# A hybrid decoder block on eight cores: x read a second time with its channels on the partitions, in place of TensorE's transposes

## The chip, the cores and the metric

The kernel runs on all 8 cores of one Trainium2 chip as one program. The time is the device time of the slowest core, in microseconds (us); the cores do not talk to each other, and each computes 256 of the 2048 positions of the output.

## The reference

One layer of a decoder block: h = RMSNorm(x), then one wide projection of h, from which two branches are fed (a gated delta rule and a differential attention), whose outputs are gated, merged and projected back. The change touches the first lines alone:

```
def rms_norm(x, w):
    y = xf * lax.rsqrt(jnp.mean(xf * xf, axis=-1, keepdims=True) + EPS)
    return y * w
...
h = rms_norm(x, norm_w)          # x: 2048 positions x 1024 channels
proj = h @ w_in
```

## The kernel before

Every core needs keys and values of all positions ahead of its own, so each works through all 2048 positions of x as 16 tiles of 128 positions (TT = 16). The function `phase_attn_proj`, the first of the kernel, makes the normed input h and the attention's projections. Its products are f32 products in three parts: each factor is split into a high and a low half (h_hi, h_lo; w_hi, w_lo), and `split3` (lines 58 to 60) issues three matmuls for one.

A matmul contracts over the partitions, so h is needed with its channels on the partitions, while x comes with positions on the partitions. For each tile t the phase does this:

- SP loads 512 KB of x into one of 4 places of a ring (`load_x`, line 239).
- ScalarE squares it and sums each row (`x_square`, L339); VectorE turns the sum into a mean plus epsilon (`x_mean`, L414); POOL raises it to the power -1/2 (L305); VectorE multiplies the tile by it in place (`x_scale`, L418).
- TensorE transposes the scaled tile in eight 128x128 pieces into the two PSUM banks of psT (`x_transpose`, L500).
- ScalarE copies each piece out, times the norm's weight of its channel, as h_hi (`x_hi`, eight operations, L346); VectorE computes the same product less h_hi as h_lo (`x_lo`, eight operations, L426).
- TensorE multiplies h by the weights of the attention's values and of the decay's logits: 8 channel blocks, 2 halves of 260 columns, 3 matmuls each, 48 in all, into two of four PSUM banks.
- ScalarE copies the logits and half of the values out (L371, L372), VectorE the other half (`ap_v_out`, L457), and SP stores the tile (L276).

The tiles are worked in the order of the list `tiles`: 16 value tiles, 16 key tiles, 2 query tiles. h stays in the SBUF, and the phases behind (`phase_chan_delta` and further) use it. The weights of the value tiles come in 4 pieces of 512 KB, which ScalarE and VectorE split (L324, L398) before tile 0 can use them; the key weights are loaded in round 0 of SP's loop.

Each engine's program is written out by hand as a loop over the tiles, and an engine works strictly in that order. What matters here is what stands in round t of each loop:

- SP: load x(t+4); in round 12 also four loads of the convolution's taps (L262); then wait until both copies of tile t are done (`s_va`, `s_vb`), and store tile t. All loads and stores go through SP's queue.
- VectorE: x_lo(t+1), x_scale(t+2), x_mean(t+3), then wait for tile t's matmuls and copy its half out.
- ScalarE: x_hi(t+1), x_square(t+3), then wait for tile t's matmuls and copy.
- TensorE: transposes of tile t+1, wait for h_lo of tile t and for the copies of tile t-2, 48 matmuls.

Of the kernel before, what the change touches and what calls it, by code (L numbers as in the profile page):

```python
# [15 lines left out]
F32 = mybir.dt.float32  # L16
# [6 lines left out]
P = 128  # L23
# [11 lines left out]
NB = 512  # L35
# [110 lines left out]
def phase_attn_proj(nc, k, ins, h_hi, h_lo, w_in, q_s, k_s, v_s):  # L146
# [6 lines left out]
    X_RING = 4  # L153
    HQ = NB // P
    CB = NB // P
    TB = KT // CB
# [13 lines left out]
    with ExitStack() as ctx:  # L170
# [6 lines left out]
        x_ring = k.early.left[:, :].rearrange("p (i d) -> p i d", i=X_RING)  # L177

        pair = lambda i: x_ring[:, i, :].rearrange("p (b n) -> p b n", b=2)
# [4 lines left out]
        ms, rms = sb("mean_square", [P, TT]), sb("rstd", [P, TT])  # L184
        ss, rs = sb("ss", [P, 2, 2 * HEADS]), sb("rs", [P, 2, 2 * HEADS])
# [13 lines left out]
        s_xsq, s_xms, s_xrs, s_xn = sem("x_squared"), sem("x_mean_ready"), sem("x_rstd_ready"), sem("x_scaled")  # L199
        s_xtr, s_xhi, s_xlo = sem("x_transposed"), sem("h_hi_ready"), sem("h_lo_ready")  # L200
# [20 lines left out]
        def _(sp):  # L221
# [26 lines left out]
            load_x(3)  # L248
# [6 lines left out]
            for n, (cat, t) in enumerate(tiles):  # L255
                if cat == V_ and t + X_RING < TT:
                    load_x(t + X_RING)
                if n == TT - X_RING:

                    with nc.allow_non_contiguous_dma(reason="convolution taps, once"):  # L260
                        for j in range(TAPS):
                            sp.dma_start(k.taps[:, :, j], k.conv_w[j].rearrange("(c p) -> p c", p=P)).then_inc(s_taps, 16)  # L262
                if cat < Q_ and n == first_of[cat]:
                    load_w(cat + 1)
                if n == first_of[Q_] - 1:
                    sp.wait_ge(s_wlo, Q_ * PIECES + 2)
                    for i in range(RAWS_FIRST):
                        load_chan(i)
                if n == first_of[Q_] + 1:
                    sp.wait_ge(s_wlo, 3 * PIECES)  # L270
                    for i in range(RAWS_FIRST, len(CHAN_FIRST)):
                        load_chan(i)
                if cat == V_:
                    sp.wait_ge(s_va, n + 1)
                    sp.wait_ge(s_vb, n + 1)
                    sp.dma_start(v_s[t * P:(t + 1) * P, :], v_out[:, n % 2]).then_inc(s_vst[n % 2], 16)  # L276
                else:
                    m = order[n]
# [11 lines left out]
        def _(pool):  # L290
# [24 lines left out]
        def _(act):  # L315
# [35 lines left out]
            act.wait_ge(s_norm, 16)  # L351
# [3 lines left out]
            split_w(V_, range(2, 3))  # L355
            x_hi(1)
            split_w(V_, range(3, PIECES))
# [35 lines left out]
        def _(dve):  # L393
# [22 lines left out]
            def x_scale(t):  # L416
                dve.wait_ge(s_xrs, t + 1)
                nc.vector.tensor_scalar(x_ring[:, t % X_RING, :], x_ring[:, t % X_RING, :], rms[:, t:t + 1], None, ALU.mult).then_inc(s_xn, 1)  # L418

            def x_lo(t):  # L420
                for b in range(TB):
                    dve.wait_ge(s_xhi, t * TB + b + 1)
                    for i in range(CB):
                        c = b * CB + i
                        h = h_hi[t // HQ][:, c, t % HQ * P:(t % HQ + 1) * P].bitcast(F32)
                        last = nc.vector.scalar_tensor_tensor(h_lo[t // HQ][:, c, t % HQ * P:(t % HQ + 1) * P], psT[:, b, i * P:(i + 1) * P],  # L426
                                                              k.norm_w[:, c:c + 1], h, ALU.mult, ALU.subtract)
                    last.then_inc(s_xlo, 1)

            x_mean(0)  # L430
            x_scale(0)
            dve.wait_ge(s_norm, 16)
            x_lo(0)
            split_w(V_, range(0, 2))
            x_mean(1)
            x_scale(1)
            split_w(V_, range(2, 3))
            x_lo(1)
            split_w(V_, range(3, PIECES))
            x_mean(2)  # L440
            for n, (cat, t) in enumerate(tiles):
# [41 lines left out]
        def _(pe):  # L483
# [9 lines left out]
            def x_transpose(t):  # L493
                pe.wait_ge(s_xn, t + 1)
                for b in range(TB):
                    if t:
                        pe.wait_ge(s_xlo, (t - 1) * TB + b + 1)
                    for i in range(CB):
                        c = b * CB + i
                        last = nc.tensor.transpose(psT[:, b, i * P:(i + 1) * P], x_ring[:, t % X_RING, c * P:(c + 1) * P], k.ident[:, :])  # L500
                    last.then_inc(s_xtr, 1)

            pe.wait_ge(s_made, 3)
            x_transpose(0)
            for n, (cat, t) in enumerate(tiles):
                rows = slice(t % HQ * P, (t % HQ + 1) * P)
                if cat == V_:
                    if 0 < t < TT - 1:
                        x_transpose(t + 1)
                    pe.wait_ge(s_xlo, (t + 1) * TB)  # L510
# [8 lines left out]
                for c in range(KT):  # L519
# [12 lines left out]
                    if n == 0 and c + 1 == 2 * PIECE:  # L532
                        x_transpose(1)
# [1806 lines left out]
```

## Time and profile before

| what | us |
|---|---|
| median of 3 runs (lowest, highest) | 832.76 (831.11, 835.83) |
| the profiled execution | 832.06 |
| its span, slowest core (core 3) | 830.3 |
| spans of the cores | 817.1 to 830.3 |
| TensorE busy in the span | 753.6 (91%) |
| VectorE, ScalarE, POOL busy | 515.4, 387.2, 150.0 |
| DMA, mean over the span | 140 GB/s |

The span runs from the first to the last instruction of a core; the execution's own time has 1.8 us around it. In the views, PE is TensorE's matmuls, DVE VectorE, ACT ScalarE, SPq a DMA as SP issues it (its duration is the issue, not the transfer). Matmul records overlap, as they are pipelined: their pace is read from their starts. "Landing" is the time from a DMA's issue to its arrival.

### The profile page before, as it was taken

The page shows a single profiled execution, that of the slowest core. Times are in us where ns is not written, and L with a number is a line of the kernel's source. Part 1 is how long each engine was busy: PE and PEld are TensorE (multiplying, and loading weights), DVE is VectorE, ACT ScalarE, POOL GpSimd, SP SyncE. Part 2 cuts the span into 40 slices and gives each one's busy share as a digit, 9 for nine tenths or more (in the row PEclk, how much of TensorE's full clock was granted, in tenths as well). Part 3 has the DMA queues.
Part 4 walks back from the last instruction along what each step waited for, and adds up shares of the span by engine and source line. Part 5 has one row for each costly group of instructions (what it writes and reads, how often), then busy time and mean ns, then how long its engine had stood idle before and what let it go on. Part 6 is the DMA issues. An engine that isn't in the chain of part 4 may idle for free. (4 is left out here: it accounts for less than half of the span.)

```text
span 830.3 us, 14357 instructions; the slowest of 8 cores (817.1 to 830.3 us)
## 1 busy us (share of the span) xinstructions
PE 753.6 (91%) x5490; PEld 656.6 (79%) x5490; DVE 515.4 (62%) x1088; ACT 387.2 (47%) x790; POOL 150.0 (18%) x154
## 2 busy tenths in 40 slices
PE   4899999999959999998999989997988779997788
PEld 3899997888848888877888888996988646776766
DVE  3545543433443757699999976871344559999751
ACT  4555532322323687766323264434424457775530
POOL 1100001552320442444000401100030200001320
PEclk9999999999989999999999989997998969999899
DMA  7644324323263344444324688989989163172531
GB/s 201 206 117 126 115 41 124 92 77 102 77 146 83 101 135 122 117 125 127 110 72 123 174 246 216 265 213 219 229 203 256 52 171 103 52 248 70 203 102 51
DMA packets 156633, 116.51 MB, mean 140 GB/s; under 512 B 24722, under 2 KB 134290, under 8 KB 156562
## 3 DMA queue, kind: packets, MB, share of 16 engines
q1 hardware_dynamic: 156564, 115.59, 50.9%
q8 instruction: 44, 0.72, 0.4%
q14 instruction: 25, 0.20, 0.1%
HBM read 79.38 MB, written 35.13 MB: 138 GB/s over the span
## 5 line engine op out<-in xcount | busy, mean ns | idle before, releaser
L58 PE MATMUL ap_ps<-ap_w_hi,h_hi 128*128 128x260 f32 (+1 forms) x400 | 134.0, 335 | 10.6 <-DVE ap_w_lo L398 9.2
L60 PE MATMUL ap_ps<-ap_w_hi,h_lo 128*128 128x260 f32 (+1 forms) x400 | 131.2, 328 | 0.0
L59 PE MATMUL ap_ps<-ap_w_lo,h_hi 128*128 128x260 f32 (+1 forms) x400 | 130.6, 327 | 0.0
L58 PE MATMUL cd_ps<-h_hi,kv_hi 128*128 128x512 f32 x256 | 104.6, 409 | 3.1 <-DVEq L1299 3.1
L60 PE MATMUL cd_ps<-h_hi,kv_lo 128*128 128x512 f32 x256 | 101.1, 395 | 0.0
L59 PE MATMUL cd_ps<-h_lo,kv_hi 128*128 128x512 f32 x256 | 100.7, 393 | 0.0
L58 PEld LDWEIGHTS ap_ps<-ap_w_hi,h_hi 128*128 128x128 f32 x400 | 77.1, 193 | 17.4 <-DVE ap_w_lo L398 5.9
L1173 DVE SCALAR_TENSOR_TENSOR cd_acc<-cd_ps,taps,cd_acc 128x512 f32<-128x512 f32 (+2 forms) x96 | 71.8, 748 | 20.3 <-ACT cd_acc L989 17.9
L60 PEld LDWEIGHTS ap_ps<-ap_w_hi,h_lo 128*128 128x128 f32 x400 | 76.9, 192 | 6.4
L59 PEld LDWEIGHTS ap_ps<-ap_w_lo,h_hi 128*128 128x128 f32 x400 | 77.0, 192 | 5.9
L1010 ACT ACTIVATE cd_silu<-cd_acc 128x512 f32<-128x512 f32 (+1 forms) x36 | 22.0, 610 | 85.1 <-DVE cd_acc L1173 85.1
L58 PEld LDWEIGHTS cd_ps<-h_hi,kv_hi 128*128 128x128 f32 x256 | 48.6, 190 | 12.3 <-DVEq L1299 3.5
L60 PEld LDWEIGHTS cd_ps<-h_hi,kv_lo 128*128 128x128 f32 x256 | 48.3, 189 | 10.7
L59 PEld LDWEIGHTS cd_ps<-h_lo,kv_hi 128*128 128x128 f32 x256 | 48.6, 190 | 9.1
L58 PE MATMUL cd_ps_own<-h_hi,kv_hi 128*128 128x256 f32 (+1 forms) x152 | 49.0, 322 | 2.5 <-DVE kv_lo L1149 2.5
L377 ACT ACTIVATE early_left<-ap_ps 128x512 f32<-128x512 f32 x18 | 10.8, 598 | 79.6 <-PE ap_ps L60 76.5
L426 DVE SCALAR_TENSOR_TENSOR h_lo<-ap_psT,norm_w_sb,h_hi 128x128 fp32r<-128x128 f32 x128 | 34.7, 344 | 21.0 <-ACT h_hi L346 21.0
L310 POOL TENSOR_TENSOR ap_rs<-ap_ss,minus_half 128x8 f32<-128x8 f32 x18 | 29.5, 1637 | 96.7 <-DVE ap_ss L465 96.7
L897 POOL TENSOR_TENSOR cd_rs<-cd_ss,minus_half 128x4 f32<-128x4 f32 (+1 forms) x20 | 19.8, 992 | 144.7 <-DVE cd_ss L1184 107.2
L1149 DVE TENSOR_TENSOR kv_lo<-w_stage,kv_hi 128x1024 fp32r<-128x1024 f32 x29 | 35.3, 1217 | 15.9 <-ACT kv_hi L989 15.9
L59 PE MATMUL cd_ps_own<-h_lo,kv_hi 128*128 128x256 f32 (+1 forms) x152 | 45.1, 297 | 0.0
L60 PE MATMUL cd_ps_own<-h_hi,kv_lo 128*128 128x256 f32 (+1 forms) x152 | 45.1, 296 | 0.0
(283 smaller groups left out, 1804.0 us busy)
## 6 DMA issues: line engine op xcount, KB each, us to landing
w_stage<-in_w_in SPq DMA_DIRECT2D x52, 512.0 KB, 7.1
early_left<-in_x SPq DMA_DIRECT2D x16, 512.0 KB, 5.3
k_s<-early_left SPq DMA_DIRECT2D x32, 256.0 KB, 2.8
a_s<-cd_out_t SPq DMA_DIRECT2D x32, 256.0 KB, 2.9
early_keys<-k_s SPq DMA_DIRECT2D x24, 256.0 KB, 7.1
v_s<-ap_v_out SPq DMA_DIRECT2D x16, 256.0 KB, 2.8
kt_s<-cd_KT_u SPq DMA_DIRECT2D x16, 256.0 KB, 2.1
lt_s<-cd_LT_u SPq DMA_DIRECT2D x16, 256.0 KB, 2.4
```

Of the source, the lines that this page charges most:

```text
L58: nc.tensor.matmul(out, w_hi, x_hi, start=first, stop=False)
L59: nc.tensor.matmul(out, w_hi, x_lo, start=False, stop=False)
L60: return nc.tensor.matmul(out, w_lo, x_hi, start=False, stop=last)
L310: nc.gpsimd.tensor_tensor(rs[:, m % 2], ss[:, m % 2], k.minus_half[:, 0:2 * HEADS], ALU.pow).then_inc(s_rs, 1)
L377: nc.scalar.activation(sq[:, m % 2], ps[:, n % RING, :], ACT.Square).then_inc(s_sq, 1)
L426: last = nc.vector.scalar_tensor_tensor(h_lo[t // HQ][:, c, t % HQ * P:(t % HQ + 1) * P], psT[:, b, i * P:(i + 1) * P], k.norm_w[:, c:c + ...
L897: nc.gpsimd.tensor_tensor(rs[:, m % 2, 0:b], ss[:, m % 2, 0:b], k.minus_half[:, 0:b], ALU.pow).then_inc(s_rs, 1)
L1010: nc.scalar.activation(silu[:, v % 2, 0:turn.width], acc[:, v % 2, 0:turn.width], ACT.Silu).then_inc(s_silu, 1)
L1149: nc.vector.tensor_tensor(lo, w_raw[:, p % RAW], hi.bitcast(F32), ALU.subtract).then_inc(s_wlo, 1)
L1173: nc.vector.scalar_tensor_tensor(part, bank(turn, back, start), tap(back), part, ALU.mult, ALU.add).then_inc(s_conv, 1)
```

## The change

The host hands x over a second time as `x_turned`, tile by tile with channels on the partitions: [16, 128, 8, 128], 512 KB a tile. The buffer that held 4 tiles of x now holds 2 of x (still needed for the squares) and 2 of the turned x. POOL multiplies the identity by the reciprocal roots of a tile (one column, a number for each position), which puts them on a diagonal; one product of a 128x128 matrix of ones with it on TensorE (`x_spread`) puts the root of each position on all partitions, in PSUM. VectorE multiplies each of the eight channel blocks of the turned tile by it and by the norm's weight, in place (`x_scale`); ScalarE copies the whole as h_hi in one operation, and VectorE subtracts in one operation for h_lo. The loops of VectorE and ScalarE keep their order; in SP's loop round t now loads x(t+3) and turned tile t+2.

```
-    X_RING = 4
+    X_RING = 2
...
-        x_ring = k.early.left[:, :].rearrange("p (i d) -> p i d", i=X_RING)
+        left = k.early.left[:, :].rearrange("p (i d) -> p i d", i=2 * X_RING)
+        x_ring = left[:, 0:X_RING, :]
+        xt_ring = left[:, X_RING:, :].rearrange("p i (c t) -> p i c t", c=KT)
...
+        diag, ones = sb("diag", [P, 2, P]), sb("ones", [P, P])
...
             def load_x(t):
                 if t >= X_RING:
-                    sp.wait_ge(s_xtr, (t - X_RING + 1) * TB)
+                    sp.wait_ge(s_xsq, t - X_RING + 1)
                 sp.dma_start(x_ring[:, t % X_RING, :], ins["x"][t * P:(t + 1) * P, :]).then_inc(s_x[t % X_RING], 16)
+
+            def load_xt(t):
+                if t >= X_RING:
+                    sp.wait_ge(s_xlo, t - X_RING + 1)
+                sp.dma_start(xt_ring[:, t % X_RING], ins["x_turned"][t]).then_inc(s_xt[t % X_RING], 16)
 
             load_x(0)
...
+            load_xt(0)
             load_w(V_, range(0, 2))
             load_x(1)
-            load_w(V_, range(2, PIECES))
+            load_w(V_, range(2, 3))
+            load_xt(1)
+            load_w(V_, range(3, PIECES))
             load_x(2)
-            load_x(3)
             decay.sync(sp)
...
             for n, (cat, t) in enumerate(tiles):
-                if cat == V_ and t + X_RING < TT:
-                    load_x(t + X_RING)
-                if n == TT - X_RING:
+                if cat == V_ and t + 3 < TT:
+                    load_x(t + 3)
+                if cat == V_ and t + 2 < TT:
+                    load_xt(t + 2)
+                if n == TT - 4:
...
+            nc.gpsimd.memset(ones[:, :], 1.0).then_inc(s_made, 1)
             decay.pool_masks(pool)
             for t in range(TT):
                 pool.wait_ge(s_xms, t + 1)
                 nc.gpsimd.tensor_tensor(rms[:, t:t + 1], ms[:, t:t + 1], k.minus_half[:, 0:1], ALU.pow).then_inc(s_xrs, 1)
+                pool.wait_ge(s_xrs, t + 1)
+                if t >= 2:
+                    pool.wait_ge(s_xb, t - 1)
+                nc.gpsimd.tensor_scalar(diag[:, t % 2], k.ident[:, :], rms[:, t:t + 1], None, ALU.mult).then_inc(s_xd, 1)
...
             def x_hi(t):
-                for b in range(TB):
-                    act.wait_ge(s_xtr, t * TB + b + 1)
-                    for i in range(CB):
-                        c = b * CB + i
-                        last = nc.scalar.activation(h_hi[t // HQ][:, c, t % HQ * P:(t % HQ + 1) * P], psT[:, b, i * P:(i + 1) * P], ACT.Copy,
-                                                    scale=k.norm_w[:, c:c + 1])
-                    last.then_inc(s_xhi, 1)
+                act.wait_ge(s_xn, t + 1)
+                nc.scalar.activation(h_hi[t // HQ][:, :, t % HQ * P:(t % HQ + 1) * P], xt_ring[:, t % X_RING], ACT.Copy).then_inc(s_xhi, 1)
...
             def x_scale(t):
-                dve.wait_ge(s_xrs, t + 1)
-                nc.vector.tensor_scalar(x_ring[:, t % X_RING, :], x_ring[:, t % X_RING, :], rms[:, t:t + 1], None, ALU.mult).then_inc(s_xn, 1)
+                dve.wait_ge(s_xt[t % X_RING], (t // X_RING + 1) * 16)
+                dve.wait_ge(s_xb, t + 1)
+                for c in range(KT):
+                    x = xt_ring[:, t % X_RING, c, :]
+                    last = nc.vector.scalar_tensor_tensor(x, x, k.norm_w[:, c:c + 1], psT[:, t % 2, 0:P], ALU.mult, ALU.mult)
+                last.then_inc(s_xn, 1)
 
             def x_lo(t):
...
+                dve.wait_ge(s_xhi, t + 1)
+                h = slice(t % HQ * P, (t % HQ + 1) * P)
+                nc.vector.tensor_tensor(h_lo[t // HQ][:, :, h], xt_ring[:, t % X_RING], h_hi[t // HQ][:, :, h].bitcast(F32), ALU.subtract).then_inc(s_xlo, 1)
...
-            def x_transpose(t):
...
+            def x_spread(t):
+                pe.wait_ge(s_xd, t + 1)
+                if t >= 2:
+                    pe.wait_ge(s_xn, t - 1)
+                nc.tensor.matmul(psT[:, t % 2, 0:P], ones[:, :], diag[:, t % 2], start=True, stop=True).then_inc(s_xb, 1)
...
-                    if 0 < t < TT - 1:
-                        x_transpose(t + 1)
-                    pe.wait_ge(s_xlo, (t + 1) * TB)
+                    pe.wait_ge(s_xlo, t + 1)
...
-                    if n == 0 and c + 1 == 2 * PIECE:
-                        x_transpose(1)
+                    if n == 0 and c == 1:
+                        x_spread(1)
+                    if cat == V_ and c == (KT - 1 if t == 0 else 2) and t + 2 < TT:
+                        x_spread(t + 2)
```

The host's part: `turned = tokens.reshape(TT, P, KT, P).transpose(0, 3, 2, 1)`, made contiguous.

## Rows read from the trace of the kernel before

**Rows 1.** List of cores: span and mean granted clock

```profile
core 1: 829.9 us, clock 0.967
...
core 3: 830.3 us, clock 0.965
```

**Rows 2.** By stage: length, busy PE, PEld, DVE, ACT, POOL; clock, DMA share, GB/s

```profile
20.00:26.00 6.00, 3.29 (x27) 3.08 (x26) 4.19 (x12) 5.22 (x13) 0.55 (x1) 0.98 0.89 240
26.00:29.00 3.00, 3.00 (x16) 3.00 (x16) 1.03 (x4) 2.24 (x10) 0.55 (x1) 0.50 0.94 276
29.00:30.00 1.00, 1.00 (x9) 1.00 (x9) 1.00 (x6) 1.00 (x3) 0.00 (x0) 0.90 1.09 393
40.00:101.00 61.00, 61.00 (x519) 61.00 (x518) 30.34 (x101) 33.41 (x110) 4.94 (x9) 1.00 0.41 119
```

**Rows 3.** Groups by line, 40 to 101 us: busy, mean ns | idle before, releaser

```profile
L58 PE MATMUL ap_ps<-ap_w_hi,h_hi 128*128 128x260 f32 x147 | 42.3, 288 | 0.0
```

**Rows 4.** Timeline of one steady tile, core 3: start us, us, engine, line

```profile
60.88 0.43 DVE L457 COPY ap_v_out<-ap_ps 128x260 f32<-128x260 f32 x1 [2.11 <-PE ap_ps L60]
...
61.39 0.33 SPq L276 DMA_DIRECT2D v_s<-ap_v_out  x1
...
61.76 0.44 SPq L239 DMA_DIRECT2D early_left<-in_x  x1
...
62.51 2.17 DVE L426 SCALAR_TENSOR_TENSOR h_lo<-ap_psT,norm_w_sb,h_hi 128x128 fp32r<-128x128 f32 x8 [1.19 <-ACT h_hi L346]
...
64.59 0.74 DVE L418 TENSOR_SCALAR early_left<-early_left,ap_rstd 128x1024 f32<-128x1024 f32 x1
...
65.25 0.15 DVE L414 TENSOR_SCALAR ap_mean_square<-ap_mean_square 128x1 f32<-128x1 f32 x1
...
68.00 0.33 SPq L276 DMA_DIRECT2D v_s<-ap_v_out  x1
```

**Rows 5.** Timeline of TensorE at the decay sums

```profile
157.49 0.39 PE L142 MATMUL ap_ps_decay<-tok_g,gt 128*128 128x64 f32 x2
157.72 0.39 PE L142 MATMUL ap_ps_decay<-tok_g,dc_ones 128*128 128x64 f32 x2
```

**Rows 6.** Timeline at the end of the value tiles: a weight split

```profile
121.92 1.06 ACT L324 ACTIVATE ap_w_hi<-w_stage 128x1024 fp32r<-128x1024 f32 x1 [1.04 <-PE ap_ps L60]
...
123.01 1.23 DVE L398 TENSOR_TENSOR ap_w_lo<-w_stage,ap_w_hi 128x1024 fp32r<-128x1024 f32 x1 [2.16 <-ACT ap_w_hi L324]
```

**Rows 7.** Loads of x from 40 to 101 us, on cores 3, 1, 5

```profile
DMA to landing us min/median/max: 4.7/5.2/5.5
...
DMA to landing us min/median/max: 5.0/5.5/6.0
...
DMA to landing us min/median/max: 3.6/4.0/4.8
```

**Rows 8.** Timeline: tap loads on SP, and the first key tile

```profile
101.46 6.50 SPq L262 DMA_DIRECT2D taps<-in_conv_w  x4
...
127.55 0.47 PE L58 MATMUL ap_ps<-ap_w_hi,h_hi 128*128 128x512 f32 x1 [1.42 <-ACT ap_v_out L372]
```

**Rows 9.** Timeline of the start: last weight split, its matmul, first store

```profile
21.91 1.12 ACT L324 ACTIVATE ap_w_hi<-w_stage 128x1040 fp32r<-128x1040 f32 x1
...
24.43 0.39 PE L58 MATMUL ap_ps<-ap_w_hi,h_hi 128*128 128x260 f32 x1 [2.71 <-DVE ap_w_lo L398]
...
26.89 0.34 SPq L276 DMA_DIRECT2D v_s<-ap_v_out  x1
```

**Rows 10.** Timeline: matmuls at a granted clock of 0.50 and of 1.00

```profile
28.05 0.42 PE L59 MATMUL ap_ps<-ap_w_lo,h_hi 128*128 128x260 f32 x1
28.26 0.42 PE L60 MATMUL ap_ps<-ap_w_hi,h_lo 128*128 128x260 f32 x1
...
62.04 0.28 PE L59 MATMUL ap_ps<-ap_w_lo,h_hi 128*128 128x260 f32 x1
62.16 0.28 PE L60 MATMUL ap_ps<-ap_w_hi,h_lo 128*128 128x260 f32 x1
```

More of the change, by code:

```diff
@@ L146, in phase_attn_proj @@
 def phase_attn_proj(nc, k, ins, h_hi, h_lo, w_in, q_s, k_s, v_s):
-    X_RING = 4
+    X_RING = 2
     HQ = NB // P
-    CB = NB // P
-    TB = KT // CB
     PIECE = 2
@@ L176, in phase_attn_proj @@
         w_hi, w_lo = sb("w_hi", [P, KT, VW], F32R), sb("w_lo", [P, KT, VW], F32R)
-        x_ring = k.early.left[:, :].rearrange("p (i d) -> p i d", i=X_RING)
-        pair = lambda i: x_ring[:, i, :].rearrange("p (b n) -> p b n", b=2)
+        left = k.early.left[:, :].rearrange("p (i d) -> p i d", i=2 * X_RING)
+        x_ring = left[:, 0:X_RING, :]
+        xt_ring = left[:, X_RING:, :].rearrange("p i (c t) -> p i c t", c=KT)
+        pair = lambda i: left[:, i, :].rearrange("p (b n) -> p b n", b=2)
         sq, kn = pair(0), pair(1)
@@ L198, in phase_attn_proj @@
         s_x, s_taps = [sem(f"x{i}_loaded") for i in range(X_RING)], sem("taps_loaded")
-        s_xsq, s_xms, s_xrs, s_xn = sem("x_squared"), sem("x_mean_ready"), sem("x_rstd_ready"), sem("x_scaled")
-        s_xtr, s_xhi, s_xlo = sem("x_transposed"), sem("h_hi_ready"), sem("h_lo_ready")
+        s_xt = [sem(f"x_transposed{i}_loaded") for i in range(X_RING)]
+        s_xsq, s_xms, s_xrs, s_xd = sem("x_squared"), sem("x_mean_ready"), sem("x_rstd_ready"), sem("x_rstd_on_diagonal")
+        s_xb, s_xn = sem("x_rstd_on_all_partitions"), sem("x_scaled")
+        s_xhi, s_xlo = sem("h_hi_ready"), sem("h_lo_ready")
         s_chi, s_clo = sem("first_weights_hi"), sem("first_weights_lo")
@@ L341, in x_hi @@
             def x_hi(t):
-                for b in range(TB):
-                    act.wait_ge(s_xtr, t * TB + b + 1)
-                    for i in range(CB):
-                        c = b * CB + i
-                        last = nc.scalar.activation(h_hi[t // HQ][:, c, t % HQ * P:(t % HQ + 1) * P], psT[:, b, i * P:(i + 1) * P], ACT.Copy,
-                                                    scale=k.norm_w[:, c:c + 1])
-                    last.then_inc(s_xhi, 1)
+                act.wait_ge(s_xn, t + 1)
+                nc.scalar.activation(h_hi[t // HQ][:, :, t % HQ * P:(t % HQ + 1) * P], xt_ring[:, t % X_RING], ACT.Copy).then_inc(s_xhi, 1)
             x_square(0)
-            act.wait_ge(s_norm, 16)
             x_hi(0)
@@ L354, in _ @@
             x_square(1)
-            split_w(V_, range(2, 3))
+            split_w(V_, range(2, PIECES))
             x_hi(1)
-            split_w(V_, range(3, PIECES))
             x_square(2)
@@ L416, in x_scale @@
             def x_scale(t):
-                dve.wait_ge(s_xrs, t + 1)
-                nc.vector.tensor_scalar(x_ring[:, t % X_RING, :], x_ring[:, t % X_RING, :], rms[:, t:t + 1], None, ALU.mult).then_inc(s_xn, 1)
-            def x_lo(t):
[L421 to L428, printed above, removed]
+                dve.wait_ge(s_xt[t % X_RING], (t // X_RING + 1) * 16)
[4 more added lines that the diff above has]
+                last.then_inc(s_xn, 1)
+            def x_lo(t):
+                dve.wait_ge(s_xhi, t + 1)
+                h = slice(t % HQ * P, (t % HQ + 1) * P)
+                nc.vector.tensor_tensor(h_lo[t // HQ][:, :, h], xt_ring[:, t % X_RING], h_hi[t // HQ][:, :, h].bitcast(F32), ALU.subtract).then_inc(s_xlo, 1)
             x_mean(0)
+            dve.wait_ge(s_norm, 16)
             x_scale(0)
-            dve.wait_ge(s_norm, 16)
             x_lo(0)
@@ L435, in _ @@
             x_mean(1)
+            split_w(V_, range(2, 3))
             x_scale(1)
-            split_w(V_, range(2, 3))
-            x_lo(1)
             split_w(V_, range(3, PIECES))
             x_mean(2)
+            x_lo(1)
             for n, (cat, t) in enumerate(tiles):
@@ L491, in transpose @@
                 last.then_inc(s_tr, 1)
-            def x_transpose(t):
[L494 to L504, printed above, removed]
+            def x_spread(t):
[3 more added lines that the diff above has]
+                nc.tensor.matmul(psT[:, t % 2, 0:P], ones[:, :], diag[:, t % 2], start=True, stop=True).then_inc(s_xb, 1)
+            pe.wait_ge(s_made, 4)
+            x_spread(0)
             for n, (cat, t) in enumerate(tiles):
@@ L2332 @@
         key_bias[:, :ahead] = NEG
-        per_core.append({"x": tokens, "key_bias": key_bias, **shared})
+        turned = _np.ascontiguousarray(tokens.reshape(TT, P, KT, P).transpose(0, 3, 2, 1))
+        per_core.append({"x": tokens, "x_turned": turned, "key_bias": key_bias, **shared})
     ins = {name: nc.dram_tensor("in_" + name, a.shape, _mybir.dt.from_np(a.dtype), kind="ExternalInput").ap()
```

## The prediction

> **What bounds the kernel now.** The first view is the list of cores. Cores 1 and 3 end within 0.4 us of each other at 829.9 and 830.3 us [rows 1]; the metric is the slowest core, so what the change costs on cores 1 and 3 is what counts. I work on core 3 and correct for core 1 at the end.
>
> The second view is busy time by stage. From 40 to 101 us, in the middle of the value tiles, TensorE is busy 61.00 of 61.00 us at a granted clock of 1.00, while VectorE is busy 30.34 us, ScalarE 33.41 us and the DMA engines 0.41 of the time [rows 2]. By line, the first matmul of each three has no idle time ahead of it in the whole stretch, 147 times [rows 3]: nothing keeps TensorE waiting, a DMA least of all. So this stage is set by TensorE, one tile every 6.61 us: the store of one value tile is issued at 61.39 us and the next at 68.00 us [rows 4]. Of this the transposes are 8 of 56 matmul slots, 6.61 x 8/56 = 0.94 us. That is the prize the change goes for. The same rows show the order that matters below: at 60.88 us both copies of a finished tile start, and 0.08 us after VectorE's copy ends (61.31) SP issues the store, and 0.37 us later the next load of x.
>
> **What the change removes and adds, priced.** TensorE: the 8 transposes (0.94 us) go, one product with ones comes. An f32 matmul that is no transpose leaves two matmul records for each instruction: the group of a decay sum has x2, and two of them start 0.23 us apart [rows 5]. Those have 64 columns; 128 columns cost between 0.23 and twice that, and I take 0.25, as eight transposes of 128 columns take 0.94. TensorE alone would then do a tile in 6.61 - 0.94 + 0.25 = 5.9 us.
>
> VectorE: before, 8 small operations of h_lo in 2.17 us, the scale of x 0.74, the mean 0.15, the copy 0.43 [rows 4]. After, 8 operations of the same form (one operand in PSUM, 128x128) make the scaled tile, 2.17 us, and one wide subtraction makes h_lo, which I price by the weight split, 1.23 us for a tile of about the same size [rows 6]. That is 4.0 us instead of 3.5. ScalarE: 8 activations become one wide copy, 1.06 us by the weight split [rows 6]. POOL gets one small operation more; it is busy 4.94 of 61 us [rows 2], and its work for a tile is due a round later: nothing. Counted as busy time the change is a gain on TensorE and bearable everywhere else. DMA: 512 KB more per tile, 1.31 MB instead of 0.79 MB; at the 119 GB/s of 41% [rows 2] the engines would be at 0.41 x 1.31/0.79 x 6.61/5.9 = 76%. Enough in the mean, so the question is when each load is issued and who waits for it.
>
> **The wait that the change adds.** The ring for x has 2 places instead of 4, and SP issues the load of turned tile t+2 in round t of its loop, behind the wait for both copies of tile t-1. VectorE scales turned tile t+2 also in its round t, ahead of the copy of tile t. So there is a circle: copy of tile t-1 on VectorE, store and two loads issued by SP, landing of turned tile t+2, eight scaling operations, the mean, copy of tile t. No work of TensorE lies in it. Before, the load that SP issued in round t was for x(t+4) and its first user came in round t+1, a whole tile later. One turn of the new circle on core 3:
> copy ends to store issued 0.08; store to x load 0.37; the x load lands 5.2 after its issue (median of 9 in the stage [rows 7]); the turned load is issued 0.44 behind it (x's issue time [rows 4]) and queued behind its bytes, so it lands when another 512 KB have come. At the fastest stretch of reads (393 GB/s) that is 1.3 us, at the stretch with the full queue at 240 GB/s [rows 2] 2.2 us; I take 1.6, nearer the fast end, because the queue is otherwise empty in this stage. Then scaling, mean and copy 2.17 + 0.15 + 0.43 less their overlap = 2.65. Sum 0.08 + 0.37 + 5.2 + 1.6 + 2.65 = **9.9 us a tile** instead of 6.61. SP issues three DMAs in a turn, some 1.3 us, and is not late. The four tap loads hold SP for 6.50 us [rows 8] in the round of tile 12; that is within a turn of 9.9, and costs nothing or a microsecond.
>
> The x load has a circle of its own, through ScalarE's square and copy. It has neither the 1.6 us of the second load nor the eight scalings, and lies inside the other.
>
> The Trainium skill ("DMA: Bandwidth & Descriptors", section "Rules for kernel authors") says to issue a transfer early and to wait for it late, so that its fixed part is covered; the change does the reverse for both loads. By the fit in its section "Anatomy of one DMA — SWDGE (gpsimd) path" (2.0 us plus the bytes at 436 GB/s) the two loads together would land after 4.4 us, an estimate from the page, and the whole would come to some 845 us; the trace does not agree, as 512 KB alone take 5.2 us. (C) below is what is left of it.
>
> **Sum over the stage (core 3).** Start: the queue is full from the beginning (240 GB/s at 0.89 [rows 2]), and the two turned tiles go ahead of the last piece of value weights. That piece's split starts at 21.91 us without waiting for it and its matmuls at 24.43 [rows 9], so it had landed by 21.9. Two loads more at 1.3 to 2.2 us each, say 3.4 together, put it at 25.3; ScalarE's split 1.1 and VectorE's 1.2 give 27.6; the last matmuls of tile 0 take 1.9 as now (24.43 to 26.89 less the copy's 0.43 and 0.08), giving 29.5. Only then comes the product for tile 2 (0.25), and VectorE must do its eight scalings (2.17) ahead of the copy of tile 0: the first store is issued at about 32.5 us instead of 26.89 [rows 9], 5.6 later. Bounds 30 and 34. Then 13 turns (turned tiles 3 to 15) at 9.9 = 128.7, to 161.2. Behind the last turn: x_hi 1.1, x_lo 1.2 and 0.1, then tile 15 on TensorE, 5.85 at the full clock or up to 7.5 with part of it at the lower one, say 6.7: 170.3. Before, tile 15 ended at 127.55 - 1.42 = 126.1 us [rows 8]; the key tiles follow it in the same way in both. Difference **+44.2 us**, core 3 at 874.5. On core 1 the loads take 5.5 us [rows 7], 13 x 0.3 = 3.9 us more: 829.9 + 44.2 + 3.9 = 878.0, so core 1 becomes the slowest. Core 5 with 4.0 us would get 13 x 1.2 = 16 us less. The profiled execution took 832.06 us, 1.8 more than its span, and the median of the runs is 0.7 above it: 878.0 + 1.8 + 0.7 = **880 us**.
>
> **TensorE's clock.** With 9.9 us a tile and 5.9 us of work, TensorE pauses 4 us in each. Once in this phase the trace shows such a pause: matmuls idle 2.71 us up to 24.43 [rows 9], and the granted clock was 0.50 from 26 to 29 us, 16 matmuls in 3.00 us instead of some 25 [rows 2]. So a part of each tile will run at 1.2 GHz. There matmuls start 0.215 us apart instead of 0.12 us [rows 10]; 16 or 17 of them at that pace make the tile 7.5 us, still inside the turn, and that costs nothing as long as the circle is longer.
>
> **The rivals.**
> (A) The circle through the turned load, as above: 880 us, chance 0.66.
> (B) The clock stays low for whole tiles, and TensorE sets the pace after all: 48 x 0.215 us [rows 10] and 0.4 for the product are 10.7 us a tile, 0.8 above A on core 3 and 0.5 on core 1, where 13 x 0.5 = 6.5: 887 us. For it: the pause comes in every tile. Against: a tile wholly at the low clock leaves no pause, and at 29 us the clock came back while matmuls ran without one. Chance 0.08. The Trainium skill ("TensorE: Matmul & The Clock Gate", section "HAM oscillation — how this bites in real kernels") describes a kernel in which every burst behind a wait for a DMA starts at the low clock; by it B and A differ only in how much of the tile is caught.
> (C) The two loads overlap, and the turned tile lands 4.5 us after its own issue, little later than x alone does. A turn is 0.08 + 0.81 + 4.5 + 2.65 = 8.0 us, 13 x 1.9 = 24 less: 856 us. For it: the read alone moves far fewer bytes per second than the 393 GB/s seen. Chance 0.13.
> (D) The reads get slower together, as 2/3 more bytes come from each core at once: 1.5 us more a turn, 900 us. Chance 0.09.
> (E) Faster: the circle does not bind and TensorE stays the bound. This needs the turned tile to land within 5.9 - 0.89 - 2.65 = 2.4 us of its issue for the whole gain, 3.1 us to break even with 6.61. Then 14 tiles save 0.7 us each, the start costs about 3, and the time is 826 us. Against it: the shortest landing of any load of this size in the stage is 3.6 us [rows 7]; at this landing the circle is not even as short as now. For it: only a misreading of the order in SP's loop. Chance 0.04.
> (F) That the product with ones costs what the transposes did: it would take 0.94 us, four times the decay sums' records. It would change nothing in A, where TensorE pauses, so it has no share of its own.
>
> **How the numbers follow.** The likeliest case gives 880 us. With landings between the row's extremes (4.7 to 6.0 us [rows 7]), the step behind them between 1.3 and 2.2 and the start between 30 and 34, A itself runs from 866 to 895. C and D widen the range to 853 and 901. What a measurement of this kernel can tell from no change is about 0.5%, 4.2 us. Slower by more: A to D, 0.96. Faster by more: most of E, 0.03. Within: 0.01.
>
> **What would show it.** In the profile after: stores of value tiles 9.9 us apart on core 3; VectorE's scaling waiting some 3 us a tile for the DMA of the turned tile; the matmuls idle 2 to 4 us a tile with the granted clock well below 1 from 30 to 160 us; the first store at 32 us; tile 15 ending at 170 us and the key tiles and all later stages of the same length as before, only shifted; the cores' spans spread by their landing times. The prediction is wrong if scaling waits for TensorE or ScalarE and not for a DMA, or if the stores are less than 7 us apart.

## The result, and the profile after

The changed kernel takes 863.82 us (median of 4 runs, 861.82 to 868.74), the kernel before, in the same comparison, 833.75 us (831.11 to 835.83). The ratio is 1.0371, 95% interval 1.0317 to 1.0425: slower by some 30 us. The forecast was 880 us, between 853 and 901. In some executions the cores of one die (0 to 3, or 4 to 7) run at a lower granted clock and take some per cent longer: the ratios here leave those out, the medians do not, and three of the four executions of the last experiment, e10, are of that kind.

The list of cores after (span and mean granted clock):

```profile
core 0: 861.6 us, clock 0.956
core 1: 849.2 us, clock 0.960
core 2: 855.2 us, clock 0.960
core 3: 843.3 us, clock 0.962
```

Against [rows 1] two things are new. Core 3, slowest before at 830.3 us, is only 13.0 us later, while core 0 is the slowest at 861.6 us. Within each pair of neighbours one core is 12 to 14 us behind the other, and in this execution it is the other one than in the profile before. That is not to be put down to the change: which core of a pair is behind differs from execution to execution of one kernel, and in the four executions of the changed kernel the slowest was core 0, 6, 3 and 5.

The value tiles on core 3, busy time by stage (the order of columns is that of [rows 2]):

```profile
32.00:154.00 122.00, 101.28 (x733) 98.58 (x732) 53.16 (x147) 36.67 (x69) 14.83 (x26) 0.90 0.44 142
```

TensorE is busy 101.28 of 122 us at a granted clock of 0.90, where [rows 2] had 1.00 from 40 to 101 us. VectorE is busy 53.16 of 122 us: no engine is full. One turn of a tile, in order of time:

```profile
49.30 0.33 SPq L288 DMA_DIRECT2D v_s<-ap_v_out  x1
...
49.67 0.43 SPq L242 DMA_DIRECT2D early_left<-in_x  x1
...
50.14 0.44 SPq L247 DMA_DIRECT2D early_left<-in_x_turned  x1
...
50.30 0.49 PE L506 MATMUL ap_psT<-ap_diag,ap_ones 128*128 128x128 f32 x2 [0.47 <-POOL ap_diag L322]
...
53.62 1.06 ACT L356 ACTIVATE ap_squares<-early_left 128x1024 bf16<-128x1024 f32 x1 [3.70 <-DMA early_left<-in_x]
...
54.92 2.15 DVE L431 SCALAR_TENSOR_TENSOR early_left<-early_left,norm_w_sb,ap_psT 128x128 f32<-128x128 f32 x8 [3.75 <-DMA early_left<-in_x_turned]
...
57.00 0.14 DVE L424 TENSOR_SCALAR ap_mean_square<-ap_mean_square 128x1 f32<-128x1 f32 x1
57.06 0.42 DVE L466 COPY ap_v_out<-ap_ps 128x260 f32<-128x260 f32 x1
...
57.55 0.33 SPq L288 DMA_DIRECT2D v_s<-ap_v_out  x1
```

Read it as a circle. SP issues the store at 49.30, the load of x at 49.67, that of the turned tile at 50.14. ScalarE's square starts when x is there (53.62), VectorE's scaling when the turned tile is there (54.92, after 3.75 us in which it waits for that DMA alone). Mean and copy follow at 57.00 and 57.06, and the copy's end releases the next store at 57.55. That is 8.25 us, and no matmul stands in it. The bracket on each line says the same: the copy, which in [rows 4] waited 2.11 us for TensorE, waits for nothing. The product with ones for the tile that is scaled at 54.92 stands at 50.30: the root was on all partitions some 4 us before the turned tile came.

The landing of x and of the turned tile on core 3 (minimum, median, maximum of 35 to 140 us), and the longest waits of 32 to 154 us (total, times, longest):

```profile
DMA to landing us min/median/max: 3.6/4.1/5.5
...
DMA to landing us min/median/max: 4.6/4.9/6.6
```

```profile
DVE early_left L431 <- DMA early_left<-in_x_turned: 55.9, 13, 5.6
ACT ap_squares L356 <- DMA early_left<-in_x: 47.5, 12, 5.3
...
PE ap_psT L506 <- POOL ap_diag L322: 19.7, 11, 3.9
```

The x load lands after 4.1 us where [rows 7] had 5.2. The turned tile lands 4.9 us after its own issue, so 4.9 + 0.48 - 4.1 = 1.3 us behind x. VectorE waited 55.9 us for it in 13 turns.

The start and the end of the stage on core 3, against [rows 9] and [rows 8]:

```profile
22.76 1.07 ACT L341 ACTIVATE ap_w_hi<-w_stage 128x1040 fp32r<-128x1040 f32 x1 [3.96 <-DMA w_stage<-in_w_in]
...
25.16 0.39 PE L58 MATMUL ap_ps<-ap_w_hi,h_hi 128*128 128x260 f32 x1 [1.83 <-DVE ap_w_lo L408]
...
26.09 1.47 POOL L318 TENSOR_TENSOR ap_rstd<-ap_mean_square,minus_half 128x1 f32<-128x1 f32 x1 [7.96 <-DVE ap_mean_square L424]
...
28.32 0.80 PE L506 MATMUL ap_psT<-ap_diag,ap_ones 128*128 128x128 f32 x2 [0.50 <-POOL ap_diag L322]
...
29.23 2.15 DVE L431 SCALAR_TENSOR_TENSOR early_left<-early_left,norm_w_sb,ap_psT 128x128 f32<-128x128 f32 x8 [2.09 <-PE ap_psT L506]
...
31.87 0.34 SPq L288 DMA_DIRECT2D v_s<-ap_v_out  x1
```

```profile
155.68 0.47 PE L58 MATMUL ap_ps<-ap_w_hi,h_hi 128*128 128x512 f32 x1 [1.42 <-ACT ap_v_out L382]
```

The first store comes at 31.87 us (26.89 before) and the first key tile at 155.68 us (127.55 before): 28.1 us are lost in the value tiles. On the eight cores the 13 turns are 8.5 to 9.1 us on average (start of the copy of tile 13 less that of tile 0, over 13), 8.83 in the mean of the cores, against 6.70 before. On core 3 nine of them take 8.1 to 8.6 us; the other four, of 9.2 to 10.1, are those in which a load lands late or is issued behind the tap loads.

### The profile page after: what moved, and what is told of

It reads as the page before. It is cut to its first block and busy times, and to the rows that moved or that the text cites. A ratio compares the mean times of both kernels' runs of the same rounds, so it can differ in the third digit from the quotient of the medians.

```text
span 861.6 us, 14113 instructions; the slowest of 8 cores (843.3 to 861.6 us)
## 1 busy us (share of the span) xinstructions
PE 755.2 (88%) x5394; PEld 656.1 (76%) x5394; DVE 522.7 (61%) x1088; ACT 368.9 (43%) x678; POOL 161.4 (19%) x171
## 5 line engine op out<-in xcount | busy, mean ns | idle before, releaser
L58 PE MATMUL ap_ps<-ap_w_hi,h_hi 128*128 128x260 f32 (+1 forms) x400 | 139.6, 349 | 13.3 <-DVE ap_w_lo L408 11.9
L60 PE MATMUL ap_ps<-ap_w_hi,h_lo 128*128 128x260 f32 (+1 forms) x400 | 136.1, 340 | 0.0
L59 PE MATMUL ap_ps<-ap_w_lo,h_hi 128*128 128x260 f32 (+1 forms) x400 | 135.9, 340 | 0.0
L58 PEld LDWEIGHTS ap_ps<-ap_w_hi,h_hi 128*128 128x128 f32 x400 | 82.9, 207 | 20.0 <-issue 7.3
L60 PEld LDWEIGHTS ap_ps<-ap_w_hi,h_lo 128*128 128x128 f32 x400 | 82.3, 206 | 6.4
L59 PEld LDWEIGHTS ap_ps<-ap_w_lo,h_hi 128*128 128x128 f32 x400 | 82.7, 207 | 5.9
L431 DVE SCALAR_TENSOR_TENSOR early_left<-early_left,norm_w_sb,ap_psT 128x128 f32<-128x128 f32 x128 | 34.5, 343 | 66.9 <-DMA early_left<-in_x_turned 66.9
```

Source lines behind the costliest of these rows:

```text
L58: nc.tensor.matmul(out, w_hi, x_hi, start=first, stop=False)
L59: nc.tensor.matmul(out, w_hi, x_lo, start=False, stop=False)
L60: return nc.tensor.matmul(out, w_lo, x_hi, start=False, stop=last)
L431: last = nc.vector.scalar_tensor_tensor(x, x, k.norm_w[:, c:c + 1], psT[:, t % 2, 0:P], ALU.mult, ALU.mult)
```

## The experiments

Theory 1 is the circle of the prediction. Rival 2 is the 8 MB more of reads. Rival 3 is the length of the chain from the mean over the root, the diagonal and the product to the scaling. "Turn" is the average just defined, as mean of the eight cores, and "stage end" the mean start of VectorE's last value copy (126.8 us before, 157.1 us after).

| kernel | turn us | stage end us | median us | ratio to before (95%) |
|---|---|---|---|---|
| before | 6.70 | 126.8 | | 1 |
| after | 8.83 | 157.1 | 863.82 | 1.0371 (1.0317 to 1.0425) |
| e1 both loads early | 6.45 | 125.9 | 835.64 | 1.0039 (0.9990 to 1.0088) |
| e2 x early | 7.68 | 140.8 | 848.18 | 1.0198 (1.0099 to 1.0297) |
| e3 turned early | 6.83 | 129.7 | 836.93 | 1.0055 (1.0006 to 1.0104) |
| e4 turned first | 8.14 | 146.6 | 855.26 | 1.0294 (1.0195 to 1.0393) |
| e5 copy first | 6.82 | 132.7 | 840.86 | 1.0118 (1.0095 to 1.0141) |
| e6 key weights late | 6.46 | 127.2 | 840.22 | 1.0114 (1.0057 to 1.0172) |
| e7 all three | 6.32 | 123.0 | 830.18 | 0.9998 (0.9965 to 1.0031) |
| e8 product four times | 8.76 | 157.8 | 861.41 | 1.0393 (1.0323 to 1.0464) |
| e9 one piece a round | 5.98 | 119.6 | 831.05 | 0.9925 (0.9893 to 0.9956) |
| e10 e9 and product four times | 6.66 | 129.0 | 849.96 | none |

Medians of different comparisons stand on different chips; the ratios are each to the kernel before on the same chip.

### e1: both loads one round earlier

```
             for n, (cat, t) in enumerate(tiles):
-                if cat == V_ and t + 3 < TT:
-                    load_x(t + 3)
-                if cat == V_ and t + 2 < TT:
-                    load_xt(t + 2)
+                if n == 0:
+                    load_x(3)
+                if n == 0:
+                    load_xt(2)
...
                     load_w(cat + 1)
+                if cat == V_ and t + 4 < TT:
+                    load_x(t + 4)
+                if cat == V_ and t + 3 < TT:
+                    load_xt(t + 3)
```

> SP issues both loads one round earlier (x(t+4) and turned tile t+3 in round t), ahead of its wait for the copies of tile t; the rings, the bytes and all other engines are as in the changed kernel. Theory 1 (the circle copy, store, load of the turned tile, landing, scaling, copy sets the pace): the circle is cut, TensorE does a value tile in 5.9 us again, the 13 turns of 8.8 to 9.1 us become 5.9, some 38 us less, and the time is about 826 us (820 to 834), below the kernel before. Rival 2 (the 8 MB more of reads slow the stage): same bytes in the stage, so no gain, 855 to 870. Rival 3 (the chain mean, root, diagonal, product, scaling is too long and keeps TensorE waiting): it stays, so at most 10 us less, 850 to 864.

The turn falls from 8.83 to 6.45 us and the 30 us are gone. The bytes are the same, so rival 2 falls; the chain of rival 3 is the same, and it falls too. But 826 us were expected, at most 834, and 835.64 came: no different from the kernel before, and not the gain that was forecast. SP and VectorE on core 5, in order of time:

```profile
26.34 0.78 SPq L247 DMA_DIRECT2D early_left<-in_x_turned  x1
...
39.56 2.16 DVE L435 SCALAR_TENSOR_TENSOR early_left<-early_left,norm_w_sb,ap_psT 128x128 f32<-128x128 f32 x8 [5.45 <-DMA early_left<-in_x_turned]
...
42.19 0.33 SPq L292 DMA_DIRECT2D v_s<-ap_v_out  x1
...
61.30 0.33 SPq L292 DMA_DIRECT2D v_s<-ap_v_out  x1
...
67.28 0.33 SPq L292 DMA_DIRECT2D v_s<-ap_v_out  x1
...
103.93 5.06 SPq L274 DMA_DIRECT2D taps<-in_conv_w  x4
109.03 2.50 SPq L247 DMA_DIRECT2D early_left<-in_x_turned  x1
111.64 0.38 SPq L292 DMA_DIRECT2D v_s<-ap_v_out  x1
```

From 61.30 to 67.28 us a steady tile takes 5.98 us, 0.63 less than in [rows 4]. Two other places give it back. Turned tile 3, issued at 26.34 us behind the key weights' 2 MB, is used at 39.56, 13.2 us later, of which VectorE waits 5.45; and in round 12 I had put the last turned tile (109.03) behind the tap loads (103.93), so the next store came 8.5 us after the one of 103.18.

### e2, e3, e4: one load at a time, and their order

e2 and e3 move only one of the two loads; e4 keeps both in their round and swaps them:

```
                 # e2
-                if cat == V_ and t + 3 < TT:
-                    load_x(t + 3)
+                if n == 0:
+                    load_x(3)
                 if cat == V_ and t + 2 < TT:
                     load_xt(t + 2)
...
+                if cat == V_ and t + 4 < TT:
+                    load_x(t + 4)
                 # e3
                 if cat == V_ and t + 3 < TT:
                     load_x(t + 3)
-                if cat == V_ and t + 2 < TT:
-                    load_xt(t + 2)
+                if n == 0:
+                    load_xt(2)
...
+                if cat == V_ and t + 3 < TT:
+                    load_xt(t + 3)
                 # e4
+                if cat == V_ and t + 2 < TT:
+                    load_xt(t + 2)
                 if cat == V_ and t + 3 < TT:
                     load_x(t + 3)
-                if cat == V_ and t + 2 < TT:
-                    load_xt(t + 2)
```

> Only x is loaded a round earlier (x(t+4) in round t); the turned tile is loaded as in the changed kernel. Theory 1: the circle through the turned tile stays whole, 859 to 868 us. If instead the x load and ScalarE's square were the circle that binds: about 830. Rival 2: no change. Rival 3: the square and so the mean come earlier, up to 10 us less.

> Only the turned tile is loaded a round earlier (t+3 in round t); x(t+3) is loaded as in the changed kernel. Theory 1: the circle through the turned tile is cut and the shorter one through x and ScalarE's square is left: 0.08 + 0.37 + 4.1 + 1.25 + 0.5 = 6.3 us a turn instead of 8.8 to 9.1, some 34 us less, 827 to 840 us, and ScalarE still waits for the DMA of x in each tile. Rival 2: no change. Rival 3: at most 10 us less.

> In each round SP issues the load of the turned tile ahead of that of x; nothing else differs from the changed kernel. Theory 1: the turned tile lands sooner by x's issue (0.48) and by the time that x's 512 KB take (0.3 to 1.3), so each of 13 turns gets 0.8 to 1.8 us shorter, until x's own circle binds: 842 to 855 us. Rivals 2 and 3: no change, 860 to 868.

e3 came as expected in its time, 836.93 us, if with a turn of 6.83 us and not 6.3. Here no engine's order and no load of x is moved, only the turned tile, so this run parts theory 1 from rival 3 most cleanly. The circle that is left shows in the waits of core 3 (45 to 110 us):

```profile
ACT ap_squares L358 <- DMA early_left<-in_x: 38.4, 10, 5.1
```

e4 missed narrowly (842 to 855 expected, 855.26 measured). It fell short of a gain of 0.8 to 1.8 us a turn: it brought 8.83 - 8.14 = 0.7. Its turn shows why; x's own circle took over:

```profile
62.76 0.33 SPq L288 DMA_DIRECT2D v_s<-ap_v_out  x1
...
63.13 0.43 SPq L247 DMA_DIRECT2D early_left<-in_x_turned  x1
...
63.60 0.45 SPq L242 DMA_DIRECT2D early_left<-in_x  x1
...
67.19 2.16 DVE L431 SCALAR_TENSOR_TENSOR early_left<-early_left,norm_w_sb,ap_psT 128x128 f32<-128x128 f32 x8 [2.50 <-DMA early_left<-in_x_turned]
...
68.45 1.06 ACT L356 ACTIVATE ap_squares<-early_left 128x1024 bf16<-128x1024 f32 x1 [5.02 <-DMA early_left<-in_x]
...
69.63 0.15 DVE L424 TENSOR_SCALAR ap_mean_square<-ap_mean_square 128x1 f32<-128x1 f32 x1 [0.29 <-ACT ap_squares L356]
69.71 0.43 DVE L466 COPY ap_v_out<-ap_ps 128x260 f32<-128x260 f32 x1
...
70.22 0.33 SPq L288 DMA_DIRECT2D v_s<-ap_v_out  x1
```

The turned tile lands early (scaling from 67.19, done at 69.35), but x, now the second, comes at 68.45; the mean waits for its square until 69.63, and store to store is 7.46 us.

e2 missed: 859 to 868 was expected, 848.18 came. I had overlooked that moving x behind the turned load also makes the turned load the first in the queue. With that, theory 1 gives 0.37 + 4.1 (its median landing on core 3) + 2.65 + 0.08 = 7.2 us a turn; on core 3 the stores at 62.52 and 69.74 us are 7.22 apart, and the average of 13 turns is 7.62. So e2 is e4 without x's circle, and fits the theory but not what I wrote.

### e5: the circle cut at its other end

```
                 if cat == V_ and 0 < t < TT - 1:
                     x_lo(t + 1)
-                if cat == V_ and t + 2 < TT:
-                    x_scale(t + 2)
                 if cat == V_ and t + 3 < TT:
                     x_mean(t + 3)
                 if cat == V_:
...
                     nc.vector.tensor_copy(v_out[...], ps[...]).then_inc(s_vb, 1)
+                if cat == V_ and t + 2 < TT:
+                    x_scale(t + 2)
```

> The loads stay where the change has them; on VectorE alone the order of round t is turned: x_mean(t+3), the copy of tile t, and only then x_scale(t+2). Theory 1: the circle is cut at its other end, as the copy no longer stands behind the scaling that waits for the turned tile; what is left is the circle through x and ScalarE's square, 6.3 to 6.5 us a turn instead of 8.8 to 9.1, so 828 to 840 us. Rival 2 (bytes) and rival 3 (the length of the chain mean, root, diagonal, product, scaling): no gain, 855 to 868.

Not a DMA is moved here, and the turn still falls from 8.83 to 6.82 us. So it is the order (copy behind a scaling that waits for the load which the previous copy released) and not the load's place as such. The edit also takes the mean ahead of the scaling, with which the chain of rival 3 starts earlier; by itself this run does not part the two, e3 does. The time, 840.86 us, is just above the range; ScalarE's square of a late x now holds the mean and with it the copy.

### e6, e7, e9: from breaking even to a gain

e6 is e1 with the key weights loaded in round 3 and the taps in round 13; e7 adds VectorE's order of e5 and puts the product behind the tile's last matmul; e9 is e7 with one piece of the key weights in each of rounds 3, 5, 7 and 9.

```
                 # e6
-                if n == TT - 4:
+                if n == TT - 3:
...
-                if cat < Q_ and n == first_of[cat]:
-                    load_w(cat + 1)
+                if cat == V_ and t == 3:
+                    load_w(K_)
+                if cat == K_ and n == first_of[cat]:
+                    load_w(Q_)
                 # e7
-                    if cat == V_ and c == (KT - 1 if t == 0 else 2) and t + 2 < TT:
+                    if cat == V_ and c == KT - 1 and t + 2 < TT:
                         x_spread(t + 2)
                 # e9
-                if cat == V_ and t == 3:
-                    load_w(K_)
+                if cat == V_ and t in (3, 5, 7, 9):
+                    load_w(K_, [(t - 3) // 2])
```

> e1 (both loads a round early) with the 2 MB of key weights loaded in round 3 instead of round 0 and the tap loads in round 13, behind the last turned tile. Theory: of the 9 us that e1 won in its steady tiles (5.98 instead of 6.61 us) it lost most in its first two tiles, where the loads of x and of the turned x stood behind the key weights in the queue, and in round 12 behind the taps. With both gone the first store comes at about 29 us instead of 32, no turn is longer than 6.5 us, the stage ends 5 to 9 us before that of e1, and the time is 820 to 828. If the queue is not the cause (but the splits or the order on VectorE): as e1, 832 to 838.

> e6 with VectorE's order of e5 and the product with ones behind the last matmul of each tile instead of behind the third channel block: the first copy no longer waits for turned tile 2. Theory: first store at 27 us, 5.98 us a tile, value tiles done at about 118 us instead of 127: 818 to 826 us, 1 to 3 below e6. If VectorE's 4 us of work a tile now come too late for TensorE: 830 or more.

> e7 with the four pieces of key weights loaded one at a time in rounds 3, 5, 7 and 9 instead of all in round 3. Theory: in e6 and e7 the 2 MB in one go held up the next loads of x, so one or two turns took 7.5 to 11 us where the others took 5.98; one piece (0.5 MB) in every second round fits between the loads. No turn above 7 us, value tiles done at 114 to 119 us on all cores instead of 119 to 126, time 818 to 825. If the long turns have another cause: as e7, 827 to 832.

e6 failed: the first copy started at 30.9 us in the mean (32.2 in e1; 29 was expected for the store behind it), and the time is 840.22 us where 820 to 828 was expected. SP on core 0 shows where the loss went:

```profile
46.27 3.12 SPq L234 DMA_DIRECT2D w_stage<-in_w_in  x4
49.70 0.52 SPq L294 DMA_DIRECT2D v_s<-ap_v_out  x1
...
55.68 0.33 SPq L294 DMA_DIRECT2D v_s<-ap_v_out  x1
...
66.98 0.33 SPq L294 DMA_DIRECT2D v_s<-ap_v_out  x1
```

Four rounds after the start all is well (49.70, 55.68), then one turn takes 11.3 us: the 2 MB issued at 46.27 stand ahead of x and the turned tile of the next rounds. The weights had only been moved, together with what they cost. e7 reaches the kernel before (0.9998), with the first copy at 28.3 us, but not the 818 to 826 us expected: 830.18. e9 spreads the weights, and no turn on any core is longer than 8.2 us (12.0 in e7); 7 was expected. Three stores on core 3, and under them its busy time from 29 to 112 us, in the columns of [rows 2]:

```profile
57.81 0.33 SPq L294 DMA_DIRECT2D v_s<-ap_v_out  x1
...
63.77 0.33 SPq L294 DMA_DIRECT2D v_s<-ap_v_out  x1
...
69.73 0.33 SPq L294 DMA_DIRECT2D v_s<-ap_v_out  x1
```

```profile
29.00:112.00 83.00, 82.40 (x691) 82.21 (x691) 52.69 (x153) 33.58 (x66) 14.98 (x26) 1.00 0.75 217
```

TensorE is busy 82.40 of 83.00 us at a granted clock of 1.00, a tile takes 5.96 us, and the stage ends at 119.6 us instead of 126.8. The ratio to the kernel before is 0.9925 (0.9893 to 0.9956): a small gain, the first version that beats the kernel before. The 831.05 us lie above the 818 to 825 expected; in proportion to the 830.83 us that the kernel before had when this was written down, that range is a ratio of 0.985 to 0.993, and the result is at its slow end. Of 7.2 us won in the stage some 6 us are left at the end (0.75% of 836.79).

### e8 and e10: is TensorE the bound, and what does the product cost?

```
+                for _ in range(3):
+                    nc.tensor.matmul(psT[:, t % 2, 0:P], ones[:, :], diag[:, t % 2], start=True, stop=True)
                 nc.tensor.matmul(psT[:, t % 2, 0:P], ones[:, :], diag[:, t % 2], start=True, stop=True).then_inc(s_xb, 1)
```

> The changed kernel with the product of ones and diagonal computed four times in a row for each tile (the same result). Theory 1: TensorE pauses in every tile, so its 3 x 0.25 = 0.75 us more are taken from the pause, except that VectorE's scaling comes no later because it waits for the DMA anyway: no change, 858 to 868 us. If TensorE set the pace of the changed kernel in any way: 13 x 0.75 = 10 us more, 872 or above.

> e9 with the product of ones and diagonal computed four times in a row for each tile. In the changed kernel the same edit cost nothing (e8), as TensorE paused in every tile. Here TensorE is to be the bound again, so 3 x 0.23 = 0.7 us more in each of 13 turns: 6.7 us a turn instead of 5.98 and 8 to 11 us more than e9. If something else sets the pace of e9: no change.

In the changed kernel three more products a tile cost nothing (turn 8.76, 861.41 us), though with more for TensorE to do its granted clock is a little higher (0.93 on core 3 from 32 to 154 us, against 0.90). They stand in a pause, here on core 3 (the first three of the four, two records each) behind 2.14 us of waiting for POOL's diagonal:

```profile
62.27 0.33 SPq L288 DMA_DIRECT2D v_s<-ap_v_out  x1
...
63.27 0.94 PE L507 MATMUL ap_psT<-ap_diag,ap_ones 128*128 128x128 f32 x6 [2.14 <-POOL ap_diag L322]
...
70.66 0.33 SPq L288 DMA_DIRECT2D v_s<-ap_v_out  x1
```

In e9 the same edit costs the full price, core 2:

```profile
75.91 1.27 SPq L294 DMA_DIRECT2D v_s<-ap_v_out  x1
...
82.55 0.33 SPq L294 DMA_DIRECT2D v_s<-ap_v_out  x1
...
89.18 0.33 SPq L294 DMA_DIRECT2D v_s<-ap_v_out  x1
```

6.64 us a tile instead of 5.96, so (6.64 - 5.96) / 3 = 0.23 us for one product. The time of e10 is not used: in its profile the delta rule alone (first to last start of its matmuls that read dl_S) takes 130 to 152 us by core, on core 1 151.6 us against 132.7 in e9, though the edit is not there. The turn is read within the stage, where all cores lie between 6.46 and 6.81 us.

## Where the prediction held, and where it did not

**The bound before, and the trade of engine time.** Right. [Rows 2] and [rows 3] gave TensorE as the bound with 0.94 us of transposes a tile; the product was taken at 0.25 us and costs 0.23 (e10), and TensorE alone does a tile in 5.96 us (e9) where 5.9 was written.

**The circle.** Right, and shown from both ends: earlier loads (e1, e3) and a copy ahead of the scaling (e5) each open it. The bytes stay in all three; the chain to the scaling stays in e1 and e3, and in the changed kernel its product is done 4 us before the scaling starts. In the turns VectorE's scaling waits for the DMA of the turned tile alone (55.9 us), as forecast.

**Its length.** The term that was mis-sized is "the x load lands 5.2 after its issue". It took 4.1 us; the step behind it was 1.3 and not 1.6. With 2.65 and 0.45 that is 8.5 us, and the turns of core 3 were 8.80 on average, not 9.9: 14 of the 16 us by which core 3's stage was over-estimated (44.2 forecast, 28.1 measured). The 0.3 us between 8.5 and 8.80 lie in the four long turns. The landing had been read on core 3 alone, while [rows 7] has it between 4.0 and 5.5 us by core; after the change all eight are at 3.9 to 4.3. In price the result lies between the forecast and rival (C), and nearer to (C): that had the turned tile 4.5 us after its own issue, 8.0 us a turn and 856 us, the forecast 5.2 + 1.6 - 0.44 = 6.4 us, 9.9 and 880; measured were 4.9, 8.8 and 863.82. So the circle was right and its price was not much better than the rival's. Rival (D), reads that get slower together, is out: the load of x landed sooner than before. The tap loads, for which nothing or a microsecond was allowed, cost some 1.4 us (the turn behind them took 9.85 us).

**The start.** 32.5 us was forecast for the first store and 31.87 measured, but for a reason other than the one given. The last piece of value weights came late by 0.7 us only (its matmul at 25.16 against 24.43), not by 3. What held the first copy was the scaling of tile 2, as written, but it began at 29.23 us and not right behind. From the matmul at 25.16 the last matmuls of tile 0 took some 2.7 us and not 1.9, most of them 0.215 us apart as at the lower clock in [rows 10]; the product then waited 0.50 us for POOL, whose work the forecast had put at nothing; and from its start to the scaling went 0.91 us where 0.25 was put. The two errors have opposite signs, and that their sum came within 0.6 us is luck.

**The end of the stage.** 9.1 us from the last turn to the end of tile 15 were forecast; 8.0 came (146.26 to 154.26).

**"All later stages of the same length as before, only shifted".** Right in the mean of the eight cores, where the value tiles lost 30.3 us and the spans 27.9 (851.6 against 823.7); wrong for each core by itself. Core 3 lost 28.1 us in the value tiles and 13.0 in its span; core 0 lost 34.2 by the last value copy and 44.3 in its span. The gated delta rule's matmuls on core 3, before and after (first and last start):

```profile
L1531 PE MATMUL dl_psA<-dl_S,dl_KT x128: 272/275/421, 506.9 to 645.6; 128*128 128x128 f32 x128
```

```profile
L1536 PE MATMUL dl_psA<-dl_S,dl_KT x128: 272/275/377, 532.5 to 662.6; 128*128 128x128 f32 x128
```

138.7 us before, 130.1 after: 8.6 us came back there. On core 0 the same stretch went from 128.8 to 131.7 us. Core 1 was to become the slowest, and core 0 did. The forecast worked the time out on cores 3 and 1 because they were the slowest in the profile before; but which core of a pair falls behind changes from execution to execution. Core 3 was forecast at 874.5 us and had 843.3. That the total missed by 16 us and not by 31 is luck in this sense: core 3 was this time the early one of its pair, and core 0, the late one of another, ran longest.

**TensorE's clock.** The pauses did lower it (0.90 over the stage, less than "well below 1" says), and as forecast that cost nothing. On core 3 it is close to 0.80 in about every second turn and 1.00 in the others; turns at 0.79 to 0.80 took 8.23, 8.59, 8.38 and 8.49 us, turns at 1.00 took 8.26, 8.38, 8.08 and 8.44. So (B) is out by the trace as well as by e8. Where TensorE waits was not forecast: for POOL's diagonal (19.7 us in 11 times), as VectorE makes the mean behind the scaling that waits.

**Issue and wait.** Issue early and wait late (the Trainium skill, "DMA: Bandwidth & Descriptors", section "Rules for kernel authors") is what e1 and e3 do, and the traces agree: same bytes, 2.4 us less a turn in e1 and 2.0 in e3. The fit of the same page's section "Anatomy of one DMA — SWDGE (gpsimd) path", made for transfers that GpSimd issues, gives 1.2 us for each further 512 KB, an estimate from the page. Here, with SP issuing, it was 1.3, while the first 512 KB took 4.1 us where the fit has 3.2.

## What to carry to other kernels

Before pricing the engine time that a change frees, follow each new load once round: who issues it, behind which wait, and whether that wait ends with an operation that stands behind the load's own user. If it does, the loop runs at the landing time plus the work between landing and issue, however idle the engines are. Large loads that nobody needs soon (here 2 MB of key weights) are best cut and spread over the rounds, as moving them whole moves their cost with them.

## What was not expected of the hardware

In all twelve profiles the spans within the pairs of cores 0 and 1, 2 and 3, 4 and 5, 6 and 7 differ by 6.9 to 15.9 us, in 48 of 48 pairs. Which core of a pair ends late changes from execution to execution, but it shows early. By the start of VectorE's last value copy, each core's times counted from its own first instruction, the cores of 35 of the 48 pairs are more than 1.2 us apart, and in all 35 the one behind there ends last. Of the 13 pairs that are closer together there, 7 end the other way round.

The gap grows in the later stages to some 12 us whether it was small or large before. Cores 1 and 0 of the kernel before are 0.0 us apart at the last value copy, 2.3 at the first of the delta rule's matmuls shown above, 10.6 at the last of them and 12.6 at the end; cores 0 and 1 of the changed kernel are 1.4, 6.9, 9.3 and 12.4 apart. In the delta rule of the kernel before, DMA engines are busy 0.91 of the time (core 3, 504 to 645 us). The Trainium skill ("DMA: Bandwidth & Descriptors", section "Bandwidth") says that with both cores of an HBM domain streaming each gets roughly half the domain's bandwidth. No run here shows it: what the traces show is that two neighbours do not end alike. That the cause is memory that they share was argued and not tested, as no kernel here ran on one core of a pair. It stays open too why the landing of x on core 3 fell from 5.2 to 4.1 us, the term that the forecast had wrong.
